# A two-layer decoder step: order of weight splits, normalised operands and small products around the stage borders

**Profile.** How to read it: one execution, slowest core, us unless ns; L and a number is a source line. 1 busy time by engine, 2 the same in 40 slices (tenths; PEclk the granted TensorE clock), 3 DMA queues, 4 the chain that set the end, 5 groups by cost and what they waited for, 6 DMA issues and landing times. The chain is left out here.

```text
span 1467.3 us, 21415 instructions; the slowest of 8 cores (1463.2 to 1467.3 us)
## 1 busy us (share of the span) xinstructions
PE 1407.4 (96%) x9050; PEld 1350.0 (92%) x9050; DVE 639.9 (44%) x935; ACT 385.4 (26%) x615; POOL 408.3 (28%) x220
## 2 busy tenths in 40 slices
PE   7999999898899999999999999999999997999998
PEld 6998999898889999999999999999998875569998
DVE  6897998336743233232313142322326655313112
ACT  6334325324440212111120202021124533221001
POOL 0579944523330303121221313031241511000000
PEclk9999999999999999999999999999999999999999
DMA  7102220610220202021211202020211328028880
GB/s 208 44 29 33 58 73 1 201 29 9 64 58 19 83 15 72 20 67 29 58 35 53 62 25 76 26 72 16 72 44 36 92 86 279 6 65 283 297 302 17
DMA packets 80694, 114.39 MB, mean 78 GB/s; under 512 B 9108, under 2 KB 67352, under 8 KB 75608
## 3 DMA queue, kind: packets, MB, share of 16 engines
q1 hardware_dynamic: 80168, 107.78, 24.8%
q0 software_dynamic: 432, 5.24, 1.1%
HBM read 111.01 MB, written 1.99 MB: 77 GB/s over the span
## 5 line engine op out<-in xcount | busy, mean ns | idle before, releaser
L342 POOL TENSOR_TENSOR w_lo<-w_raw,w_hi 128x1024 fp32r<-128x1024 f32 x80 | 195.5, 2446 | 593.2 <-ACT w_hi L337 593.1
L65 PE MATMUL gate_bank<-operand_hi,w_hi 128*128 128x344 f32 (+1 forms) x560 | 180.4, 322 | 10.7 <-POOL operand_lo L269 3.6
L66 PE MATMUL gate_bank<-operand_lo,w_hi 128*128 128x344 f32 (+1 forms) x560 | 180.3, 322 | 0.0
L67 PE MATMUL gate_bank<-operand_hi,w_lo 128*128 128x344 f32 (+1 forms) x560 | 179.8, 321 | 0.0
L66 PE MATMUL up_bank<-operand_lo,w_hi 128*128 128x344 f32 (+1 forms) x536 | 171.3, 320 | 0.0
L65 PE MATMUL up_bank<-operand_hi,w_hi 128*128 128x344 f32 (+1 forms) x536 | 171.3, 319 | 0.0
L67 PE MATMUL up_bank<-operand_hi,w_lo 128*128 128x344 f32 (+1 forms) x536 | 170.9, 319 | 0.0
L1550 DVE TENSOR_TENSOR summed<-summed,down_bank 128x344 f32<-128x344 f32 (+1 forms) x224 | 114.3, 511 | 94.4 <-PE down_bank L67 94.4
L65 PE MATMUL proj<-operand_hi,w_hi 128*128 128x344 f32 (+1 forms) x432 | 139.9, 324 | 6.5 <-POOL w_lo L342 6.5
L1428 ACT CAST hidden_hi<-hidden 128x344 fp32r<-128x344 f32 (+1 forms) x66 | 31.6, 479 | 409.2 <-DVE hidden L1532 409.2
L66 PE MATMUL proj<-operand_lo,w_hi 128*128 128x344 f32 (+1 forms) x432 | 138.6, 321 | 0.0
(11 more groups left out here) (385 smaller groups left out, 2929.4 us busy)
## 6 DMA issues: line engine op xcount, KB each, us to landing
w_raw<-in_conv_blocks SPq DMA_DIRECT2D x27, 512.0 KB, 5.9
w_raw<-in_w_ffn_gate SPq DMA_DIRECT2D x22, 512.0 KB, 5.3
w_raw<-in_w_ffn_up SPq DMA_DIRECT2D x22, 512.0 KB, 5.1
w_raw<-in_w_ffn_down SPq DMA_DIRECT2D x22, 512.0 KB, 3.8
w_gate<-in_own_gate_tiled SPq DMA_DIRECT2D x11, 1024.0 KB, 7.0
w_up<-in_own_up_tiled SPq DMA_DIRECT2D x11, 1024.0 KB, 9.9
w_down<-in_own_down_tiled SPq DMA_DIRECT2D x11, 1024.0 KB, 12.3
summed<-in_w_o_tiled SPq DMA_DIRECT2D x1, 4096.0 KB, 17.3
```

The costliest lines, as they stand in the source:

```text
L65: pe.matmul(out, w_hi(k), x_hi(k), start=(k == 0), stop=False)
L66: pe.matmul(out, w_hi(k), x_lo(k), start=False, stop=False)
L67: mm = pe.matmul(out, w_lo(k), x_hi(k), start=False, stop=(k == chunks - 1))
L342: pool.tensor_tensor(self.c.w_lo[s][:], self.c.raw[r][:], self.c.w_hi[s][:].bitcast(F32), ALU.subtract).then_inc(self.lo_set, 1)
```

**Timings so far.**

- time, median of 3 runs: 1469.02 us
- profiled execution, its own time: 1469.1 us
- its span, slowest core (core 0): 1467.3 us
- spans of the 8 cores: 1463.2 to 1467.3 us
- TensorE (PE) busy: 1407.4 us (96%)
- TensorE weight loads busy (overlapped): 1350.0 us (92%)
- VectorE (DVE) busy: 639.9 us (44%)
- GpSimd (POOL) busy: 408.3 us (28%)
- ScalarE (ACT) busy: 385.4 us (26%)
- PE busy in the convolution stage, 39 to 262 us: 215.5 of 223 us
- PE busy in the output projection, 262 to 362 us: 94.6 of 100 us
- PE busy in the main part of the feed-forward, 435 to 1106 us: 669.9 of 671 us

**Computes.**

```python
def conv_mixer(h, state_a, state_b, w_in, wa, ba, lng, lnb, wb, w_out):
    a_val, a_gate, b_gate, c_gate, b_in = jnp.split(h @ w_in, ...)
    glu = a_val * jax.nn.sigmoid(a_gate)
    a = jax.nn.silu(layernorm(causal_dwconv(concat(state_a, glu), wa) + ba, lng, lnb))   # 31 taps
    z = c_gate * b_in
    b = b_gate * causal_dwconv(concat(state_b, z), wb)                                   # 3 taps
    return jnp.concatenate([a, b], axis=-1) @ w_out
...
# layer 0, and after it layer 1 with mla_project / mla_attend / mla_output in place of conv_mixer
yp = yp + rmsnorm(op, mix_post_gain[layer])
fp = swiglu_ffn(rmsnorm(yp, ffn_pre_gain[layer]), w_gate, w_up, w_down)   # (silu(h @ wg) * (h @ wu)) @ wd
yp = yp + rmsnorm(fp, ffn_post_gain[layer])
# mla_project: u = h @ w_in; latent = rmsnorm(u[kv part], kvg); key = rope(u[rope part]); queries from rmsnorm(u[q part])
```

**Modification.** In the convolution stage, each block's weight split (`high` on ScalarE, `low` on GpSimd) is issued ahead of the early convolution taps of that place instead of behind them, and the sum over the sample taps is put between two parts of the third channel chunk's taps. In the output projection the residual is reloaded later, the norm's sums are placed inside a later product, and a third feed-forward weight block is loaded ahead. At the start of the feed-forward the operand of the second token group is made in two halves, that of the third group chunk by chunk, and TensorE waits for each half or chunk inside the product; the product order of the first blocks changes, and VectorE makes two weight blocks' low parts. At its end the low parts of the last hidden block are made earlier. In the latent and query part VectorE multiplies by the sines between the key norms instead of behind all of them, GpSimd multiplies by the cosines first and copies the core's own residual later, and one weight load moves behind the stores. The core of the diff; where a list of calls is replaced, the old list is in the listing above:

```diff
+        SAMPLE_AT = EARLY_TAPS[2] + 8
...
                     take(n)
+                if RAW <= n + RAW < AHEAD:
+                    stream.high(act, n + RAW, done, done_count(n, GROUPS - 1))
                 for i, w in early.get(n, []):
                     early_tap(i, w)
-                if RAW <= n + RAW < AHEAD:
-                    stream.high(act, n + RAW, done, done_count(n, GROUPS - 1))
                 if n == LN_SUMS:
...
-                if (s, i) in ((C_GATE, 1), (C_GATE, 2)):
-
-                    if i > 1:
-                        pool.wait_ge(chunk_added, i - 1)
-                    pool.wait_ge(tap, taps_by_dve(i))
-                    pool.wait_ge(sample_summed, 2)
-                    pool.tensor_tensor(chunk_sum, mix[:, 0, :] if i == 1 else chunk_sum, mix[:, i, :], ALU.add).then_inc(chunk_added, 1)
-                for x, w in early.get(n, []):
-                    if w:
-                        m = early_adds(x, w)
-                        pool.wait_ge(early_set, early_order.index((x, w)) + 1)
-                        pool.wait_ge(early_added, m)
-                        pool.tensor_tensor(mix[:, x, 0:SEQ], mix[:, x, 0:SEQ], early_scratch[m % 2], ALU.add).then_inc(early_added, 1)
...
                 if n + RAW < AHEAD:
                     stream.low(pool, n + RAW)
+                if (s, i) in ((C_GATE, 1), (C_GATE, 2)):
+
+                    if i > 1:
+                        pool.wait_ge(chunk_added, i - 1)
...
             convolve(1)
+            convolve(2, SAMPLE_AT)
             sum_sample_taps()
-            convolve(2)
+            convolve(2, start=SAMPLE_AT)
             short_convolve(0)
...
+    SUM_AT = (0, CC, 0)
...
-                if m == 1 + RAW:
+                if m == DC - 2:
                     for g in range(GROUPS):
                         sp.dma_start(c.y[:, :, c.groups[g]], turned_tokens(t, g, 0, DC)).then_inc(y_landed, 16)
             for n in range(2):
                 stream.load(sp, CONV_BLOCKS + DC + n)
+            stream.load(sp, CONV_BLOCKS + DC + 2, c.next_landed)
 
...
-                stream.product(pe, ring[n % BANKS][:, 0:c.widths[g]], CONV_BLOCKS + m, c, g).then_inc(done, 1)
-                for u in {13: [0], 17: [1], 20: [2]}.get(n, []):
-                    norm.sum(pe, u)
+                u = {14: 0, 18: 1, 21: 2}.get(n)
+                stream.product(pe, ring[n % BANKS][:, 0:c.widths[g]], CONV_BLOCKS + m, c, g,
+                               lambda k: norm.sum(pe, u) if u is not None and k == SUM_AT[u] else None).then_inc(done, 1)
...
-            for m in range(2, 6):
+            for m in range(2, 2 + RAW):
                 high(m)
             for n in range(len(tiles)):
                 take(n)
+                if n == EARLY:
+                    high(2 + RAW)
...
-    first_pair = [(f, g) for g in range(G) for f in (0, 1)]
-    last = FC - 1
-    order = first_pair + [(f, g) for f in range(2, FC) for g in range(G)]
-    at = {x: n for n, x in enumerate(order)}
+    rest = [(f, g) for f in range(2, FC) for g in range(G)]
+    order = [(0, 0), (0, 1), (1, 0), (1, 1), (0, 2), (1, 2)] + rest
+    gate_order = [(0, 0), (1, 0), (0, 1), (1, 1), (0, 2), (2, 0), (1, 2)] + rest[1:]
+    up_order = [(0, 0), (1, 0), (0, 1), (1, 1), (0, 2), (1, 2)] + rest
+    at, gate_at, up_at = ({x: n for n, x in enumerate(xs)} for xs in (order, gate_order, up_order))
...
-        norm = Norm(nc, ctx, c, "ffn0", [(1, "pre", c.y, DC, ROW_FFN_PRE, c.acc), (2, "post", c.acc, DC, ROW_MIX_POST, c.acc),
-                                         (2, "late", c.y, DC, ROW_FFN_PRE, c.y)], space, down_bank[0], folds=2)
+        norm = Norm(nc, ctx, c, "ffn0", [(1, "plain", c.y, DC, ROW_FFN_PRE, c.acc), (2, "plain", c.acc, DC, ROW_MIX_POST, c.acc),
+                                         (2, "plain", c.y, DC, ROW_FFN_PRE, c.y)], space, down_bank[0], folds=2, early=(1,))
+        HALVES = ((0, CC), (CC, DC))
+        first_normed, first_hi, first_lo = sem("first_half_normed"), sem("first_half_hi"), sem("first_half_lo")
+        late_normed, late_residual, late_hi, late_lo = (sem(f"late_{n}") for n in ("half_normed", "half_residual", "chunk_hi", "chunk_lo"))
...
+            def sum_at(u, chunk):
+                return lambda k: norm.sum(pe, u) if k == chunk else None
+
+            def wait_half(k):
+                if k % CC == 0:
+                    pe.wait_ge(first_lo, k // CC + 1)
+
+            def wait_chunk(k):
+                pe.wait_ge(late_lo, k + 1)
...
+            gate(0, 0)
+            up(0, 0, sum_at(0, CC))
+            gate(1, 0)
+            up(1, 0)
+            gate(0, 1, wait_half)
+            up(0, 1, sum_at(1, 1))
+            gate(1, 1)
+            up(1, 1)
+            gate(0, LATE_GROUP, wait_chunk)
+            up(0, LATE_GROUP, sum_at(2, CC))
+            gate(2, 0)
+            gate(1, LATE_GROUP)
+            up(1, LATE_GROUP)
             for q in range(1, FFN_PAIRS):
                 for g in range(G):
...
+            def first_high(part):
+                a, b = HALVES[part]
+                act.wait_ge(first_normed, part + 1)
+                act.copy(c.hi[:, a:b, c.groups[1]], c.acc[:, a:b, c.groups[1]]).then_inc(first_hi, 1)
+            def late_high(part):
+                act.wait_ge(late_residual, part + 1)
+                for k in range(*HALVES[part]):
+                    act.activation(c.hi[:, k, c.groups[LATE_GROUP]], c.y[:, k, c.groups[LATE_GROUP]], ACT.Copy,
+                                   scale=c.param[:, ROW_FFN_PRE + k:ROW_FFN_PRE + k + 1]).then_inc(late_hi, 1)
             norm.square(act, 0)
             high(block_at["gate", 1])
+            silu(0, 0)
+            norm.root(act, 0)
             high(block_at["up", 1])
...
             norm.square(act, 1)
+            first_high(0)
             split(0, 0)
...
+            first_high(1)
+            norm.gain(act, 1)
+            silu(0, 1)
+            norm.root(act, 1, first_normed, len(HALVES))
             silu(1, 0)
+            split(0, 1)
+            late_high(0)
+            late_high(1)
+            act.wait_ge(late_residual, len(HALVES))
+            norm.square(act, 2)
+            high(block_at["gate", 2])
+            norm.root(act, 2, late_normed, len(HALVES))
+            silu(1, 1)
+            silu(0, LATE_GROUP)
             split(1, 0)
...
             split(1, 1)
...
+            split(0, LATE_GROUP)
+            high(block_at["down", 0])
+            silu(1, LATE_GROUP)
+            split(1, LATE_GROUP)
...
+                if n in LOW_BY_DVE:
+                    continue
+                if n - 1 in LOW_BY_DVE:
+                    stream.wait(pool, n - 1)
                 stream.low(pool, n)
...
+            def first_scale(part):
+                for k in range(*HALVES[part]):
+                    ins = dve.scalar_tensor_tensor(out=c.acc[:, k, c.groups[1]], in0=c.y[:, k, c.groups[1]], scalar=c.param[:, ROW_FFN_PRE + k:ROW_FFN_PRE + k + 1],
+                                                   in1=norm.rstd[:, 0:c.widths[1]], op0=ALU.mult, op1=ALU.mult)
+                ins.then_inc(first_normed, 1)
+            def first_low(part):
+                a, b = HALVES[part]
+                dve.wait_ge(first_hi, part + 1)
+                dve.tensor_tensor(c.lo[:, a:b, c.groups[1]], c.acc[:, a:b, c.groups[1]], c.hi[:, a:b, c.groups[1]].bitcast(F32), ALU.subtract).then_inc(first_lo, 1)
+            def late_scale(part):
+                (a, b), cols, n = HALVES[part], c.groups[LATE_GROUP], c.widths[LATE_GROUP]
+                dve.wait_ge(norm.gained, 1)
+                ins = dve.tensor_tensor(c.acc[:, a:b, cols], c.acc[:, a:b, cols], norm.rstd[:, 0:n].unsqueeze(1).to_broadcast([P, b - a, n]), ALU.mult)
+                ins.then_inc(late_normed, 1)
+                dve.wait_ge(late_normed, part + 1)
+                dve.tensor_tensor(c.y[:, a:b, cols], c.y[:, a:b, cols], c.acc[:, a:b, cols], ALU.add).then_inc(late_residual, 1)
+            def late_low(k):
+                dve.wait_ge(late_hi, k + 1)
+                dve.scalar_tensor_tensor(out=c.lo[:, k, c.groups[LATE_GROUP]], in0=c.y[:, k, c.groups[LATE_GROUP]],
+                                         scalar=c.param[:, ROW_FFN_PRE + k:ROW_FFN_PRE + k + 1], in1=c.hi[:, k, c.groups[LATE_GROUP]].bitcast(F32),
+                                         op0=ALU.mult, op1=ALU.subtract).then_inc(late_lo, 1)
             norm.fold(dve, 0)
...
+            stream.low(dve, LOW_BY_DVE[0])
+            norm.invert(dve, 0)
+            multiply(0, 0)
+            first_scale(0)
+            first_scale(1)
+            first_low(0)
+            first_low(1)
             norm.fold(dve, 1)
...
             low(0, 0)
+            norm.invert(dve, 1)
+            late_scale(0)
+            multiply(0, 1)
+            late_scale(1)
+            for k in range(DC):
+                late_low(k)
+            low(0, 1)
+            norm.fold(dve, 2)
+            stream.wait(dve, LOW_BY_DVE[1] - 1)
```

(80 more changed lines are left out.)

91 lines of the change are left out of this document (40 added, 51 removed).

**Predicted.** TensorE, busy 1407.4 of 1467.3 us, was taken to bound the kernel. Gains of 5.5 + 1.5 + 4.5 + 1.5 + 1 + 3 = 17 us, less 1 us for new waits, gave 1453 us, range 1445 to 1464 us.

**Effect.** The kernel now needs 1.6% less time.

| | before | changed |
|---|---|---|
| time, median | 1468.21 us (4 runs, lowest 1466.37) | 1446.44 us (4 runs, 1445.73 to 1447.03) |
| profiled execution, its own time | 1469.1 us | 1446.62 us |
| its span, slowest core | 1467.3 us | 1444.8 us |
| TensorE busy | 1407.4 us (96%) | 1402.4 us (97%) |
| VectorE, ScalarE, GpSimd busy | 639.9, 385.4, 408.3 us | 635.6, 395.6, 400.6 us |

The ratio is 0.9844, with a 95% interval of 0.9818 to 0.9869: 1.6% faster, clear of the noise and inside the 2% that the forecast called the same. One execution of before (1609.23 us) had a lowered clock and is left out of the ratio; the other three have a median of 1467.40 us, 21.0 us above the changed kernel's.

What follows compares the result with a forecast made beforehand.

Steps and rivals of the forecast that it cites:

- the 1 us set aside for new waits: Whole kernel: 1 us taken off the 17 us sum of gains for waits the change might newly create.
- Convolution stage: Five waits for low parts of weight blocks cost 6.5 us; splits ahead of early taps win 5.5 us.
- the later taps do not hold up the layer norm: Convolution stage: sample-tap sum no longer stalls VectorE for 7.6 us, so the layer norm should not be late.
- Output projection: TensorE's 1.7 us wait for the folded squares should go, winning 1.5 us.
- Start of the feed-forward: Halves and chunks take 4.5 of 6 us of operand waits; fewer pauses win 1.5 of 3.7 us of clock.
- Last feed-forward block: The last feed-forward block gives 1 us.
- Query part: The 3.8 us wait for the key's sine product mostly goes, with slower clock over the following 95 us: 3 us.
- The way to a slower kernel that I had named: Late feed-forward chains and later taps holding up the layer norm give back 17 us and some 10 more: 1479 us.

Runs made afterwards that it cites:

- two other variants: The changed kernel with whole operands waited for, and the changed kernel with the state store later; the query stretch took 24.3 us in each.

**Why the prediction was right, and where its terms were not.**

The forecast was 1453 us, 16 us won; 1446.44 us were measured, 21.8 won by the medians, near the lower end of the range (1445 to 1464 us). The main cause is the one it named: the large products stayed as they were, and TensorE's waits around stage borders shrank. The largest part, 9.2 of 22.1 us, came at the start of the feed-forward, where the wait time of TensorE at one clock fell from 8.6 to 1.1 us; with whole operands waited for again, that stretch took 64.9 in place of 61.7 us at full clock. (At that clock the old code took 70.2 us, so 8.5 of the 9.2 us are there: 7.5 of idle and 1.0 of busy time.)

That the number lay inside the range is in part luck, since the errors of the terms cancel: the convolution stage brought 3.5 us less than forecast, the other stages 7.0 us more, 1.6 us came in the `w_uv` products that had no term, and the 1 us set aside for new waits is the rest of the difference of 6.1 us. Had the convolution stage brought its 5.5 us, the time would have been about 1443 us (an estimate from these terms), outside the range.

- **Convolution stage, 5.5 us forecast for the weight waits, 2.0 measured.** This step failed. The weight waits did go (6.5 to 0.4 us on the slowest cores), but GpSimd's adds of the early convolution taps, put behind its weight splits, kept ScalarE waiting for a scratch buffer for 7.7 us with its copies out of PSUM behind the tap, and TensorE waited 3.9 us for the copies. Behind that pause the clock was at half speed (0.50 granted from 156 to 162 us), and the stage's busy time rose by 1.9 us on one core (172.7 for 170.8). With one add moved back ahead, the wait was gone and the stage took 173.4 in place of 175.8 us, on a chip other than that of the result; that is 5.3 us under the 178.7 us of the kernel before, close to what was forecast. The forecast that the later taps do not hold up the layer norm was right: its part took 45.1 us in both.
- **Output projection, 1.5 us forecast, 2.9 measured.** The wait for the squares fell from 1.7 to 0.2 us, as forecast. I had left out the wait for ScalarE's copies, 2.4 us on the slowest core of before and 0.3 us on another, which the changed kernel has not; that one weight split moved behind the first copies is the likely reason, and no run isolated it.
- **Start of the feed-forward, 4.5 us of operand waits and 1.5 us of clock forecast, 9.2 measured.** The sizes were off. Only 2.1 of the 3.6 us that TensorE waited for GpSimd's low parts of operands lie here; the other wait, of 1.6 us, is in the key projection and stayed. So 4.5 us is what the two operand waits here cost together (2.1 and 2.4), and all of it went: the forecast had the number by luck, as part of 6 us. The sums of squares inside products (1.8 us) and the wait for `hidden` (0.8 us) were not in the sum at all. And the clock is not a term beside the waits: with the old code a core at clock 1.00 took 70.2 us, 8.6 of them idle, and one at 0.93 took 71.3 with 5.9 idle, so a slower TensorE mostly ate its own waiting.
- **Last feed-forward block, 1 us forecast, 1.3 measured.** Right: the wait of 1.1 us for the low parts of the last hidden block is gone.
- **Query part, 3 us forecast, 5.1 measured.** The wait went from 3.8 to 0.4 us, and the clock from 0.94 to 1.00 brought 1.7 us of busy time (23.1 to 21.4); the forecast took too little of both. The clock was won in this part itself, not in the 95 us behind it, where I had read it: attention took 84.4 us in both kernels. The reason was half right. The product that TensorE waited for is the queries' own sine product, which stands behind the key's. VectorE's new order, the sines between the norms, brings 1.3 us (with that order undone in the changed kernel the stretch took 25.6 us, beside 24.3 in two other variants whose clock fell at the same place); moving GpSimd's cosine product out of VectorE's way, which the forecast did not name, brings 3.2 (28.1 to 24.9 us with that alone), since a multiplication of 0.57 us on VectorE had taken 3.09 us beside it. The other 0.6 us was not split further.
- **No term for the `w_uv` products, 1.6 us measured.** That is the clock alone: the same 32 matmuls at a mean of 0.72 or at 1.00. The changed kernel on another chip had 5.8 to 6.1 us there on four cores of eight, so I don't count it as the change's own.

The way to a slower kernel that I had named, that the reordered chains give back all, did not come about.

**What to carry to other kernels.**

Put on the list of costs every wait in the stretch that is reordered, not only those that the change is named for, and place each row's sum by its times in the trace: here 2.4 us of waiting for copies, 1.8 us for sums and 0.8 us for `hidden` went that no term had counted, and 1.6 us of a counted wait stayed. When work is moved ahead on an in-order engine, ask who waits for what now stands behind it, two engines further too; with two scratch buffers a late add on GpSimd became a pause of TensorE. Look for a long GpSimd product over operands in SBUF beside a VectorE instruction that others wait for: here 2.4 us of the one cost the other 2.5 us. And ask what TensorE meets when it comes earlier: with the cosines first alone it ran into a gather that had not landed, and waited up to 3.0 us for it.

Read a gain of this size together with the clock. On a second chip, a variant of the changed kernel that differs only in the place of one store had the stretch at 0.81 in its profile on all cores and took 1468.5 to 1470.6 us in ten executions, where the kernel before took from 1467.2 us on.

**What the runs showed of the hardware.**

- A VectorE multiplication of 0.57 us took 3.09 us while a GpSimd product of 2.41 us ran; it ended 0.37 us behind it. In the trace it is one long instruction, not idle time, so no view of waits shows it.
- The half-speed clock (1.2 GHz) comes with the pauses, as 0.50 granted for 6 us behind the pause of 3.9 us, but not with each: the same `w_uv` stretch of one kernel took 4.4 us on some cores and 5.8 to 6.1 on others, with the same work ahead of it. What decides it was not isolated.
- A third level, a granted clock of 0.81, came for some 160 us at a time on two, four or all eight cores at once: on one chip from 1191 to 1198 us on in three kernels and from 22 us on in a fourth, on another from about 265 us on in two. It made the output projection 106.3 in place of 97.4 us, and attention 98.2 in place of 84.4. The Trainium skill, "TensorE: Matmul & The Clock Gate", Part 1, "Seeing it yourself" (the note on the peak-current limiter), names a level of 13/16 that takes a whole die and holds while the load lasts; 0.81 agrees, but here it also came on two cores of a die while the other two stayed at full clock, and for 160 us of a load that lasts the whole kernel. The profiled executions of the result show none of it.
